# Between the layers: turning the residual sum without its norm, and putting the root in later

**Profile.** How to read it: one execution, slowest core, us unless ns; L and a number is a source line. 1 busy time by engine, 2 the same in 40 slices (tenths; PEclk the granted TensorE clock), 3 DMA queues, 4 the chain that set the end, 5 groups by cost and what they waited for, 6 DMA issues and landing times.

```text
span 650.9 us, 9998 instructions
## 1 busy us (share of the span) xinstructions
PE 624.5 (96%) x3324; PEld 527.8 (81%) x3324; DVE 448.4 (69%) x701; ACT 334.5 (51%) x728; POOL 350.8 (54%) x339
## 2 busy tenths in 40 slices
PE   5899999999999999999999999999899999998998
PEld 4788778888888888888877888788688888886876
DVE  3486177979788797883236398515779999998531
ACT  5352184675747667484326535323466754665320
POOL 4556396546565465643442454448655577554251
PEclk9999999999999999999999999999899999999999
DMA  7433122112121121211110222232321221131141
GB/s 255 106 103 98 49 83 81 49 48 64 47 81 48 48 64 34 84 45 65 65 65 33 98 97 90 88 98 54 101 74 49 81 81 27 54 98 49 32 162 64
DMA packets 61773, 49.08 MB, mean 75 GB/s; under 512 B 7728, under 2 KB 48816, under 8 KB 61744
## 3 DMA queue, kind: packets, MB, share of 16 engines
q1 hardware_dynamic: 58064, 48.25, 24.0%
q10 hardware_dynamic: 3680, 0.46, 0.5%
HBM read 44.50 MB, written 2.10 MB: 72 GB/s over the span
## 4 chain that ended last, share of the span: by engine, by line
PE 71%; DVE 18%; ACT 5%; issue 4%; DMA 1%; DVEq 0%; POOL 0%; SPq 0%; ACTq 0%
PE bank L586 19%; PE bank L588 18%; PE bank L587 18%; PE bank L700 6%; PE bank L714 3%; PE bank L685 2%; DVE hi L1468 2%; ACT pr L1301 2%; DVE small L1665 1%; DVE pr L1686 1%; DVE h_hi L1431 1%; DVE v L1383 1%; DMA xs<-in_x 1%; DVE lo L1473 1%; ACT v L986 1%
## 5 line engine op out<-in xcount | busy, mean ns | idle before, releaser
L477 POOL TENSOR_TENSOR w_lo<-w_raw,w_hi 128x512 fp32r<-128x512 f32 x100 | 143.5, 1435 | 8.0
L465 POOL TENSOR_TENSOR w_lo<-w_raw,w_hi 128x512 fp32r<-128x512 f32 x60 | 81.8, 1370 | 121.4 <-ACT w_hi L1001 121.3
L475 POOL CAST w_hi<-w_raw 128x512 fp32r<-128x512 f32 x100 | 74.8, 748 | 130.4 <-DVE pr L1686 37.6
L586 PE MATMUL bank<-w_hi,h_hi 128*128 128x512 f32 x320 | 128.6, 402 | 5.8 <-DVE h_lo L1389 2.8
L586 PE MATMUL bank<-h_hi,w_hi 128*128 128x512 f32 x320 | 129.7, 405 | 2.7 <-ACT q L1213 1.5
L588 PE MATMUL bank<-w_hi,h_lo 128*128 128x512 f32 x320 | 125.9, 394 | 0.0
L588 PE MATMUL bank<-h_hi,w_lo 128*128 128x512 f32 x320 | 125.8, 393 | 0.0
L587 PE MATMUL bank<-w_lo,h_hi 128*128 128x512 f32 x320 | 125.8, 393 | 0.0
L587 PE MATMUL bank<-h_lo,w_hi 128*128 128x512 f32 x320 | 125.6, 393 | 0.0
L586 PEld LDWEIGHTS bank<-w_hi,h_hi 128*128 128x128 f32 x320 | 60.7, 190 | 19.3 <-DVE h_lo L1389 3.5
L586 PEld LDWEIGHTS bank<-h_hi,w_hi 128*128 128x128 f32 x320 | 60.5, 189 | 17.0 <-ACT q L1213 1.4
(11 more groups left out here) (174 smaller groups left out, 1197.3 us busy)
## 6 DMA issues: line engine op xcount, KB each, us to landing
w_raw<-in_a_w_in SPq DMA_DIRECT2D x64, 256.0 KB, 2.8
w_raw<-in_w_kv SPq DMA_DIRECT2D x32, 256.0 KB, 3.0
w_raw<-in_b_w_in SPq DMA_DIRECT2D x32, 256.0 KB, 2.8
w_raw<-in_a_w_out SPq DMA_DIRECT2D x16, 256.0 KB, 2.7
w_raw<-in_b_w_out SPq DMA_DIRECT2D x16, 256.0 KB, 2.9
xs<-in_x SPq DMA_DIRECT2D x4, 512.0 KB, 5.2
qrot<-qs SPq DMA_DIRECT2D x32, 64.0 KB, 2.0
out_x<-xs SPq DMA_DIRECT2D x8, 256.0 KB, 2.6
```

The lines of the kernel that those rows point to most:

```text
L465: nc.gpsimd.tensor_tensor(w_lo[s][:, :], w_raw[s][:, :], w_hi[s][:, :].bitcast(F32), ALU.subtract).then_inc(s_w, 1)
L475: nc.gpsimd.tensor_copy(w_hi[s][:, :], w_raw[s][:, :]).then_inc(s_whi, 1)
L477: nc.gpsimd.tensor_tensor(w_lo[s][:, :], w_raw[s][:, :], w_hi[s][:, :].bitcast(F32), ALU.subtract).then_inc(s_w, 1)
L586: pe.matmul(o, ahi, bhi, start=start, stop=False, skip_group_check=True)
```

**Old kernel.**

- time, median of 3 runs: 653.1 us (651.19 to 653.69)
- time of the profiled execution: 652.19 us
- its span: 650.9 us
- PE busy: 624.5 us (96%)
- DVE busy: 448.4 us (69%)
- ACT busy: 334.5 us (51%)
- POOL busy: 350.8 us (54%)
- chain that ended last, by engine: PE 71%, DVE 18%, ACT 5%
- PE busy from 338 to 342, and from 342 to 346: 3.15 us, 2.76 us
- slab 0 of group 0 on TensorE: 343.88 to 346.74
- DVE busy from 366 to 390: 19.38 of 24 us

**Computes.**

```python
def rms_norm(x, g):
    y = x * lax.rsqrt(jnp.mean(x * x, axis=-1, keepdims=True) + EPS) * g
    return y

x = x + stick_breaking_layer(x, a_norm_g, a_w_in, a_w_out)   # ends: (silu(gate) * o) @ w_out

# shared_kv: both inputs are normed rows of the same x, with gains of their own
h = rms_norm(x, kv_norm_g)
k, v = jnp.split(h @ w_kv, 2, axis=-1)
k = apply_rope(rms_norm(k.reshape(B, S, 8, 2, 64), k_norm_g), cos, sin)

# diff_layer
h = rms_norm(x, norm_g)
q, gate = jnp.split(h @ w_in, 2, axis=-1)
q = apply_rope(rms_norm(q.reshape(B, S, 8, 2, 64), q_norm_g), cos, sin)
o = differential_attention(q, k, v, lam)
x = x + (silu(gate) * rms_norm(o, subln_g) * (1 - lam_init)) @ w_out
```

**Patch.** The sum xs itself is turned, in two halves of four feature tiles: the first behind slab 1 of the output projection's half 1, the second behind slab 1 of group 0 of the keys and values. The turned tile is split with the gain of the keys and values into h2 (sum_hi, sum_lo), and copied with the gain of q, unrounded, into kraw (sum_raw). The fillers ahead of the turns are gone. Keys and values are multiplied by the row's root rx when they are copied out of PSUM. For q the roots are turned by TensorE (turn_roots), copied to og, and multiplied on VectorE with the raw copy (query_scale) before the split into h1 (query_hi, query_lo). The groups of keys and values get banks from a table.

```diff
-BUSY_A, BUSY_B = 30, 14
-SPLITS_B = [(0, 0), (1, 0), (0, 1), (2, 0), (1, 1), (3, 0), (2, 1), (3, 1),
-            *((k, to) for k in range(4, KT) for to in (0, 1))]
+BUSY_A = 30
+TURN_BANK = [7, 6, 1, 2, 3, 4, 5, 0]
+KV_BANK = [1, 2, 6, 7, 0, 3, 4, 5, 1, 2, 0, 3, 4, 5, 1, 2]
+KV_PRIOR = {n: max(m for m in range(n) if KV_BANK[m] == KV_BANK[n]) for n in range(8, 16)}
...
+    def raw_input(k):
+        return kraw[:, k % TT, cols(k // TT * HALF, HALF)]
...
+        def turn_sum(half):
+            for k in range(half * TT, half * TT + TT):
+                for t in range(TT):
+                    pe.wait_ge(s_x2, half * TT + t + 1)
+                    tr = pe.transpose(bank[TURN_BANK[k]][:, cols(t * P, P)], xs[:, t, cols(k * P, P)], ident[:, :])
+                tr.then_inc(s_tp, 1)
         for k in range(KT):
             bulk_step(G_OUT + KT + k, TT, k, h2_hi, h2_lo, banks_of=OUT_BANK_A)
-        pe.wait_ge(s_x2, TT)
-        keep_busy(h2_hi[:, 0, :], BUSY_B)
-        turn_input(0, 4, 1, 0)
+            if k == 1:
+                turn_sum(0)
+        def turn_roots():
+            pe.wait_ge(s_rx, 2)
+            pe.wait_ge(s_raw, TT + 1)
+            for t in range(TT):
+                tr = pe.transpose(bank[3][:, cols(t * P, P)], rx[:, t:t + 1].to_broadcast([P, P]), ident[:, :])
+            tr.then_inc(s_rt, 1)
...
+        def kv_step(grp, k):
+            if k:
+                bulk_step(kv_slab(grp * KT + k), 4 * grp, k, h2_hi, h2_lo, banks_of=KV_BANK)
+                return
+            for t in range(TT):
+                if grp >= 2:
+                    pe.wait_ge(s_vk, V_BY_ACT + KV_PRIOR[4 * grp + t] + 1)
+                bulk_step(kv_slab(grp * KT), 4 * grp, 0, h2_hi, h2_lo, banks_of=KV_BANK, tiles=(t,))
...
                 if grp == 0:
-                    pe.wait_ge(s_h, split_no(1, k, 0))
-                elif k == 0:
+                    pe.wait_ge(s_h, KT + k + 1)
+                    if k == 0:
+                        pe.wait_ge(s_raw, TT)
+                if grp == 1 and k == 0:
+                    pe.wait_ge(s_raw, KT)
+                    pe.wait_ge(s_rc, 1)
+                if kv_slab(grp * KT + k) == H_Q0 + 2:
                     pe.wait_ge(s_h, 3 * KT)
...
-                bulk_step(kv_slab(grp * KT + k), 4 * grp, k, h2_hi, h2_lo, s_vk, V_BY_ACT)
+                kv_step(grp, k)
...
-                if grp == 0 and k < 4:
-                    turn_input(k + 4, k + 5, 1, split_no(1, k, 1))
+                if grp == 0 and k == 1:
+                    turn_sum(1)
+                if grp == 0 and k == 4:
+                    turn_roots()
...
-        for t in range(TT):
-            squares(1, t, 1)
-        root(tiny[:, 0:4], tiny[:, 4:8], R_B)
-        norm_last_rows(1)
+        def sum_hi(k):
+            act.wait_ge(s_tp, KT + k + 1)
+            act.wait_ge(s_wu, G_OUT + KT + k + 1)
+            A(h2_hi[:, k, :], bank[TURN_BANK[k]][:, :], ACT.Copy, scale=gain[:, 1, k:k + 1]).then_inc(s_hh, 1)
+        def sum_raw(k):
+            act.wait_ge(s_h, KT + k + 1)
+            A(raw_input(k), bank[TURN_BANK[k]][:, :], ACT.Copy, scale=gain[:, 2, k:k + 1]).then_inc(s_raw, 1)
+        def query_hi(k):
+            act.wait_ge(s_f, k + 1)
+            A(h1_hi[:, k, :], (g32, ge)[k % 2][:, :], ACT.Copy).then_inc(s_hh, 1)
...
-            A(dst[:, n % TT, cols((n % 8) // TT * HALF, HALF)], bank[n % 6][:, :], ACT.Copy).then_inc(s_vk, 1)
+            A(dst[:, n % TT, cols((n % 8) // TT * HALF, HALF)], bank[KV_BANK[n]][:, :], ACT.Copy,
+              scale=rx[:, n % TT:n % TT + 1]).then_inc(s_vk, 1)
...
-        for k, to in SPLITS_B:
-            split_input(1, k, to)
-            if k >= 4 and to:
-                kv_hi(k)
-        kv_hi(8, 9, 10)
+        for k in range(TT):
+            sum_hi(k)
+        for k in range(TT):
+            sum_raw(k)
+        for t in range(TT):
+            squares(1, t, 1)
+        kv_hi(4)
+        root(tiny[:, 0:4], tiny[:, 4:8], R_B)
+        kv_hi(5)
+        for k in range(TT, KT):
+            sum_hi(k)
+        kv_hi(6)
+        for k in range(TT, KT):
+            sum_raw(k)
+        kv_hi(7)
+        act.wait_ge(s_rt, 1)
+        A(og[:, :], bank[3][:, :], ACT.Copy).then_inc(s_rc, 1)
+        kv_hi(8)
+        query_hi(0)
+        query_hi(1)
+        kv_hi(9)
+        query_hi(2)
+        query_hi(3)
+        kv_hi(10)
+        query_hi(4)
+        query_hi(5)
+        act.wait_ge(s_f, TT)
         for n in range(4):
             bulk_copy(n)
         kv_hi(11)
+        query_hi(6)
+        query_hi(7)
         for n in range(4):
             key_square(n)
...
+        def sum_lo(k):
+            dve.wait_ge(s_hh, KT + k + 1)
+            STT(out=h2_lo[:, k, :], in0=bank[TURN_BANK[k]][:, :], scalar=gain[:, 1, k:k + 1], op0=ALU.mult,
+                in1=h2_hi[:, k, :].bitcast(F32), op1=ALU.subtract).then_inc(s_h, 1)
+        def query_scale(k):
+            dve.wait_ge(s_raw, k + 1)
+            dve.wait_ge(s_rc, 1)
+            if k >= 2:
+                dve.wait_ge(s_h, 2 * KT + k - 1)
+            TTN((g32, ge)[k % 2][:, :], raw_input(k), og[:, :], ALU.mult).then_inc(s_f, 1)
+        def query_lo(k):
+            dve.wait_ge(s_hh, 2 * KT + k + 1)
+            TTN(h1_lo[:, k, :], (g32, ge)[k % 2][:, :], h1_hi[:, k, :].bitcast(F32), ALU.subtract).then_inc(s_h, 1)
         add_residual(G_OUT, 2 * TT, 0, OUT_BANK_A)
+        for k in range(TT):
+            sum_lo(k)
         add_residual(G_OUT, 2 * TT, 1, OUT_BANK_A)
-        norm_rows(1)
-        for k, to in SPLITS_B:
-            split_input(1, k, to)
+        row_roots(1)
+        for k in range(TT, KT):
+            sum_lo(k)
+        query_scale(0)
+        for k in range(KT):
+            if k + 1 < KT:
+                query_scale(k + 1)
+            query_lo(k)
```

More of the change, by code:

```diff
@@ L255, in build @@
     s_tp = sem("input_turned")
+    s_raw = sem("raw_input_copied")
+    s_rt = sem("roots_turned")
+    s_rc = sem("roots_copied")
+    s_f = sem("input_scaled")
     s_hh = sem("input_hi")
@@ L333, in build @@
     lam_p, lam_s = par[:, 400:528], par[:, 528:532]
-    def split_no(n, k, to):
-        return k + 1 if n == 0 else KT + 1 + SPLITS_B.index((k, to))
+    def raw_input(k):
+        return kraw[:, k % TT, cols(k // TT * HALF, HALF)]
     def in_pe_order(m):
@@ L813, in _ @@
                 if grp == 0:
-                    pe.wait_ge(s_h, split_no(1, k, 0))
-                elif k == 0:
+                    pe.wait_ge(s_h, KT + k + 1)
[5 more added lines that the diff above has]
+                if kv_slab(grp * KT + k) == H_Q0 + 2:
                     pe.wait_ge(s_h, 3 * KT)
-                if kv_slab(grp * KT + k) == H_Q0 + 2:
                     pe.wait_ge(s_kc, KT)
                     project(H_Q0, h1_hi, h1_lo, bank[6][:, :])
-                bulk_step(kv_slab(grp * KT + k), 4 * grp, k, h2_hi, h2_lo, s_vk, V_BY_ACT)
+                kv_step(grp, k)
                 if kv_slab(grp * KT + k) == H_Q0 + 2:
                     sums(q=0)
-                if grp == 0 and k < 4:
-                    turn_input(k + 4, k + 5, 1, split_no(1, k, 1))
+                if grp == 0 and k == 1:
+                    turn_sum(1)
+                if grp == 0 and k == 4:
+                    turn_roots()
                 if grp * KT + k in turn_after:
@@ L987, in squares, with norm_last_rows @@
               accum_out=ssx[:, half * TT + t:half * TT + t + 1]).then_inc(s_sq, 1)
-        def norm_last_rows(n):
-            act.wait_ge(s_rx, n + 1)
+        def norm_last_rows():
+            act.wait_ge(s_rx, 1)
             for half in (0, 1):
@@ L1008, in root, with split_input @@
             A(dst, dst, ACT.Exp, scale=-0.5).then_inc(s_ry, 1)
[L1010 to L1016, removed]
+        def split_input(k):
+            act.wait_ge(s_tp, k + 1)
+            A(h1_hi[:, k, :], bank[4 + k % 4][:, :], ACT.Copy, scale=gain[:, 0, k:k + 1]).then_inc(s_hh, 1)
         nc.scalar.preload_act_table_set("natural_log_exp_and_others")
@@ L1022, in _ @@
         root(tiny[:, 0:4], tiny[:, 4:8], R_A)
-        norm_last_rows(0)
+        norm_last_rows()
         def load_params():
@@ L1041, in _ @@
         for k in range(KT):
-            split_input(0, k, 0)
+            split_input(k)
             if k == 3:
@@ L1370, in _, with row_roots @@
         V.tensor_copy(neg_one[:, :], ge[:, P:2 * P]).then_inc(s_cstr, 1)
-        def norm_rows(n):
+        def row_roots(n):
             dve.wait_ge(s_sq, 8 * n + 8)
@@ L1378, in norm_rows @@
             newton(tiny[:, 0:4], tiny[:, 4:8], tiny[:, 8:12], rx, R_A + n).then_inc(s_rx, 1)
-            dve.wait_ge(s_rx, n + 1)
+        def norm_rows():
+            dve.wait_ge(s_rx, 1)
             for half in (0, 1):
@@ L1383, in norm_rows, with split_input @@
                     TS(v32[:, t, seg], xs[:, t, seg], rx[:, t:t + 1], None, ALU.mult).then_inc(s_xn, 1)
[L1385 to L1392, removed]
+        def split_input(k):
+            dve.wait_ge(s_hh, k + 1)
```

(6 more changed lines are left out.)

**Forecast.** TensorE was taken to bound the kernel, released here by VectorE; 6.7 us gained in group 0 and lost again waiting for key tiles (-6.7 + 6.7, give or take one) gave 652.8 us, no change, range 649.6 to 655.6.

**After the run.** Run time went up by 0.53%.

| | before | after |
|---|---|---|
| median of 13 runs | 653.1 us | 656.14 us |
| ratio to before, 95% interval | | 1.0053 [1.0038, 1.0068] |
| profiled execution, its span | 652.19, 650.9 us | 656.14, 654.7 us |
| PE, DVE, ACT, POOL busy | 624.5, 448.4, 334.5, 350.8 us | 624.3, 453.7, 338.7, 352.3 us |
| chain that ended last, DVE's share | 18% | 21% |

The change made the kernel slower by about 3 us. TensorE is as busy as before, though the 14 fillers are gone, and its waits and its clock make up the difference.

The account below looks back on a forecast made before the run.

Parts of the forecast that it names:

- back on the old timetable: TensorE in group 1 waits about 5 to 6 us for the first two turned key tiles, using up its lead.
- the next release: After group 0, VectorE's keys' chain releases TensorE; before, the second key tile had 0.2 us of slack.
- The 16 operations' cost: VectorE's products and differences for q's input, ahead of the keys' chain, take 0.94 us each on average.
- The rival for a slower time: q's 16 operations take 1.2 us each beside GpSimd, chain starts 4 us later, about 657 us; slower by over 0.5%: 0.13.
- the output projection's last banks come free for the sum at 334.65: Before the change, 9.2 us lay between this time and the first key/value matmul at 343.88.
- 6.7 us of lead: TensorE ends group 0 of the keys and values some 6.7 us earlier, at about 361.4 instead of 368.1.
- the forecast's sum: Group 0's gain and the wait in group 1 cancel: -6.7 + 6.7, give or take one; nothing behind changes.
- the reductions start at 369.5 to 370.5, the very time of before: On VectorE, q's 16 operations end at about 369, then the keys' reductions start; before, the chain began at 369.57.
- hand-overs to ScalarE: Between q's operations ending at about 369 and the keys' reductions on VectorE; with them the reductions start at 369.5 to 370.5.

**Why the prediction was wrong.**

It said 652.8 us, no change, with 649.6 to 655.6; the change measured 656.14, ratio 1.0053 [1.0038, 1.0068].

**Main cause.** The hand-over between the layers became shorter by 5.2 us on TensorE, but the 16 VectorE operations that scale and split q's input (15.0 us busy, 16.3 with a wait) now stand ahead of the keys' chain (the keys' reductions, norm and rotation on VectorE), which TensorE needs ready behind slabs 12 and 13 of the keys and values. With q's preparation left out (VectorE's 16 operations and ScalarE's eight) the kernel took 645.98 us, 0.9906 of before; with it, TensorE waits 1.75 us for slab 12's weights and 5.17 us for the first key tile, and its clock falls in that stop.

**The step that failed: "back on the old timetable".** The prediction let TensorE wait for the first two turned key tiles until just the lead was used up. The waits took 6.9 us and the low clock 1.8 more, against a lead of 5.2. Three things were missing, told below: the chain began 1.9 us later than before, its first tile took 2.0 us longer, and the stop cost TensorE its clock.

**Right: the gain would be held up at the keys' chain.** The prediction had the chain as the next release, with 0.2 us of slack at the second tile. With the chain's inputs 1.3 us earlier (roots turned behind slab 3) the first key turn came 1.3 us earlier, and the median by as much, though there the intervals overlap (ratio 1.0034 [1.0020, 1.0048]). The 16 operations' cost was right too: 0.94 us each was forecast, 15.0 / 16 = 0.94 measured. In part this is luck: 0.94 was the mean of another product, and here it is made of 12 operations at about 0.7 us, three at 1.8 and one at 1.4.

The rival for a slower time named 657 us, close to what was measured, but not by its mechanism. It wanted 1.2 us for each of the 16 operations and a chain 4 us late at its start; the start was 1.9 us late.

**Wrong: "the output projection's last banks come free for the sum at 334.65", so 6.7 us of lead.** 334.65 is the start of VectorE's first addition, when the first of four row tiles was done. The other three, nine matmuls 0.23 us apart, ran for 2.0 us more. Slab 12 began at 378.59 before and could have begun at 373.42 after (its last matmul ahead started at 373.19, and they are 0.23 apart): the lead was 5.2 us. For the same reason the projection's end after was about 338.5 and not 336.7, and q's first product ran at 355.2 and not 353.8. The smaller lead alone costs nothing in the forecast's sum, where TensorE waits the lead away; the later start of q's work does.

**Wrong: "the reductions start at 369.5 to 370.5, the very time of before".** They started at 371.5, 1.9 us later than before and 1 to 2 us later than forecast. Most of that is q's first product, 1.4 us later than assumed, as just told. The forecast had left 0.5 to 1.5 us for hand-overs to ScalarE, and VectorE waited 1.2 us for one: query_lo(6), since ScalarE had the copies of group 0 between query_hi(5) and query_hi(6). The timeline of ScalarE, after (L1232 query_hi, L1238 copies, L1037 w_hi):

```profile
365.56 0.63 ACT L1232 ACTIVATE h_hi<-ge 128x512 fp32r<-128x512 f32 x1 [1.90 <-DVE ge L1663]
366.10 2.41 ACT L1238 ACTIVATE kraw<-bank,small 128x512 f32<-128x512 f32 x4
368.38 0.64 ACT L1037 ACTIVATE w_hi<-w_raw 128x512 fp32r<-128x512 f32 x1
368.90 0.64 ACT L1232 ACTIVATE h_hi<-g 128x512 fp32r<-128x512 f32 x1
...
373.31 0.61 ACT L1037 ACTIVATE w_hi<-w_raw 128x512 fp32r<-128x512 f32 x1
```

**Not foreseen: a key tile beside GpSimd's backlog.** In the same rows slab 12's rounding comes last, at 373.31. So the weights fell behind, TensorE waited for them, and GpSimd then made four w_lo without a gap:

```profile
374.00 1.26 POOL L471 TENSOR_TENSOR w_lo<-w_raw,w_hi 128x512 fp32r<-128x512 f32 x1 [3.60 <-ACT w_hi L1037]
376.43 6.05 POOL L471 TENSOR_TENSOR w_lo<-w_raw,w_hi 128x512 fp32r<-128x512 f32 x4 [1.17 <-ACT w_hi L1037]
```

All but the last operation of the first key tile ran beside them, and it took 6.9 us (376.55 to 383.49). The same tile before took 4.9 us:

```profile
374.69 1.72 DVE L1599 TENSOR_TENSOR kn<-kraw,small 128x512 f32<-128x512 f32 x1
376.45 0.69 DVE L1603 TENSOR_TENSOR kc<-kn,cg_k 128x512 f32<-128x512 f32 x1
377.06 1.85 DVE L1606 TENSOR_TENSOR ks<-kn,sg_k 128x256 f32<-128x256 f32 x2
378.94 0.69 DVE L1609 TENSOR_TENSOR kc<-kc,ks 128x512 f32<-128x512 f32 x1
```

The product with cg_k took 1.64 us instead of 0.69 and the two with sg_k 2.88 instead of 1.85: that is the 2.0 us. With slab 12 rounded ahead of the last two query_hi TensorE no longer waited for its weights, but the tile still took 6.9 us beside four w_lo and the kernel 656.49 us, so the place of that one rounding isn't what makes the backlog. It goes with q's work: with q's preparation left out the w_lo came one by one (369.30, 371.76) and the tile took 5.0 us (369.42 to 374.38). The Trainium skill, page "SBUF — State Buffer", section "SBUF: two separate sides", has the rule on the shared port pair: a VectorE operation with two SBUF inputs and a GpSimd operation that reads SBUF exclude each other for the whole instruction. The trace agrees, as far as durations can show it: products of 128x512 at 0.69 us alone, and at 1.6 to 1.8 beside a w_lo.

**Not foreseen: the clock.** "Back on the old timetable" had no price for the stop. The granted clock was 1.00 in the whole stretch before; after, it was 0.50 from 382 to 386. With 21 filler matmuls in the wait the distance from the first to the second key turn fell from 5.01 to 3.27 us. The page "TensorE: Matmul & The Clock Gate" of the Trainium skill, section "Wait — 56ns, not 53.3ns?", gives 426.7 ns from start to start for 512 columns at 1.2 GHz; the trace has 0.43 us.

The sum closes: the first tile was ready 3.9 us later (1.9 chain, 2.0 tile); 1.7 us of that was slack before (ready 379.63, turned 381.31), so the first turn moved by 2.2 us (381.31 to 383.55); the clock added 1.8, and the second turn moved by 4.0. The span grew by 3.8.

**Would the rest have been a gain?** Not with the later key turns tried. With the first four two slabs and the last four one slab later the wait of 5.17 us and the low clock are gone, and the kernel took 652.11 us, 1.0007 [0.9981, 1.0032] of before: slab 12's wait stayed, and a new one came at the fifth key turn, 2.75 us. With the roots also turned one slab earlier it was 2.77 us, and in both kernels the fifth turn came 11.56 us behind the fourth. The last two key squares of the second half stand behind ScalarE's copy of the fourth turned tile, VectorE waited 1.91 us for them, and the fifth tile took 7.0 us beside four w_lo. These kernels also have one slab less between the two turns than the change. How the wait is shared among these is open, and so is whether a plan with four slabs there gains.

**What to carry to other kernels.**

A hand-over that TensorE no longer waits at is only a gain if the next thing it waits for moves forward too. Before work is taken off the path, follow the engine that gets it on to its next delivery with a consumer in program order, and count idle time there as slack only from the moment when its inputs exist: VectorE's idle 9.5 us before the keys' reductions looked free, but q's work, 16 us long, couldn't start before 355.2, 14 us ahead of when they had begun. Read the end of a stage from its last matmul, not from the first reader's start, and put a price on a stop of TensorE beyond its length: 5.2 us of waiting cost 7.0 here.

**What the runs showed of the hardware.**

- The clock does not follow a stop's length alone. Behind a wait of 2.75 us at the fifth key turn, in the kernel with the later key turns, the granted clock stayed at 1.00, and behind one of 2.77 us at the same turn, in the kernel that also turned the roots earlier, it went to 0.50.
- A longer stop cost more than its length: with 7.4 us instead of 5.2 the time to the next key turn was 6.0 us instead of 5.0, and 3.3 with the stop filled.
- VectorE's products of 128x512 with two SBUF inputs took 0.69 us alone and 1.6 to 1.8 us beside a w_lo of GpSimd (376.55 and 378.32 beside it, 383.41 and 384.12 alone).
- Kernels with the same code up to there reached the turn of the sum's second half at 341.5, 341.9, and 343.7 to 344.4 us. This spread of 2 to 3 us, whose cause is open, is as large as the effects studied, so single spans can't rank them.
